# A two-block network on one core: buffers for expert weights given back at other times, the first expert's rows gathered in two halves, and a table of columns loaded first

## The chip, the core and the metric

The kernel runs on one core of a Trainium2 chip. The core has a matrix engine (PE, whose weight loads show as PEld), a vector engine (DVE), a scalar engine (ACT), a general engine (POOL) and a sequencer (SP) that mostly issues transfers; 16 DMA engines carry what SP, ACT and POOL issue, each issuer on a queue of its own. The metric is the device time of one execution in microseconds (us), compared with the kernel before.

## The reference, cut to what matters

Input x is 512 rows of 1024 float32 values. Two blocks follow one another; the change lies in the first.

```python
def first_block(x, ...):
    h = rmsnorm(x, norm1_g)
    p = h @ w_in                                 # 1024 -> 1536: LRU input, gate, Fourier input
    c = centred_depthwise_conv(p[..., :512], conv_w, conv_b)
    y_lru = gelu(p[..., 512:1024]) * (rglru(c, forward) + rglru(c, backward))
    y_four = fourier_mix(p[..., 1024:])
    x = x + concat([y_lru, y_four]) @ w_out
    x = x + expert_choice_moe(rmsnorm(x, norm2_g), w_router, w_gate, w_up, w_down)
    return rmsnorm(x, normf_g)

def expert_choice_moe(h, w_router, w_gate, w_up, w_down):
    aff = softmax(h @ w_router)                  # 16 experts
    gate, idx = top_k(aff of each expert, 64)    # each expert takes its 64 best rows
    xin = h[idx]
    eo = (silu(xin @ w_gate) * (xin @ w_up)) @ w_down   # 1024 -> 2048 -> 1024
    return scatter_add(gate * eo, idx)
```

Each expert has 24 MB of weights, read once; all 16 have 402 MB. The second block (attention, a state-space part, gates) has little weight beside that and is left as it is.

## The kernel before

The program is written engine by engine, with semaphores between them; every area of the on-chip memory is placed by hand (`area`), and areas share addresses where their times of use don't meet.

The first block projects x (weight units 0 to 7, each split into a high and a low part by ACT and DVE), runs the LRU and Fourier parts, and multiplies by w_out in four units, 8 to 11, in that order. ACT copies a unit's high part (`weights_hi`, L1265), DVE subtracts it for the low part (`weights_lo`, L1721), and only then PE starts on it (`split`). PE then transposes x (`turned`), computes the router's logits (`routed`, L782; `logits`, L878), and DVE and ACT make the softmax `aff`. The first expert's 64 rows are found ahead of all others: PE spreads its scores (`row0`, L885), DVE counts for each row how many are larger (L1954, four instructions; the mask `earlier`, 128x896, breaks ties) and makes the selection matrix `sel`; PE multiplies the rows by it into bank 0 (`gather`, L907), ACT copies the result (`first_rows`, L1404), PE transposes it in four pieces (L924), DVE scales it (`gathered`) into `xinT`, and the first expert starts (L961: gate and up; L1019: down). `busy(n)` gives PE products that nobody reads (L712). The ranks of the other experts are found by eight rounds on DVE (`top_scores`, L1948 and L1949).

An expert's weights come in 12 pieces of 2 MB: `m` 0 to 7 alternate gate and up, 8 to 11 are down. Pieces 0 to 11 of the first expert go to six `wide` areas, three `early` areas, one `lent` (piece 5) and one `extra` (piece 10) area, and the last piece, in halves, to the first `wide` area as PE gives it back. From then on nine areas are a ring: each later load waits on SP until PE has used the piece that stood there (`unit_used`). SP issues in program order, so a wait holds back all loads behind it. `load(11, ...)` is the fourth w_out unit; it waits for `gt_free`, the end of the LRU scans. The early areas lie where other data lie in the first block: pieces 8 and 9 wait for the router's logits and for `sel_ready`.

ACT issues the constants `cst` first and the table `cols` (gains, biases, router weights, 210 KB) after the first tile's deviation (L1238). DVE waits for `cols` ahead of normalising the fourth tile of x (L1755, L1759), and PE for that tile ahead of its last transposes.

Of the kernel before, what the change touches and what calls it, by code (L numbers as in the profile page):

```python
# [31 lines left out]
ALU = mybir.AluOpType  # L32
# [3 lines left out]
P = 128  # L36
# [101 lines left out]
def build(nc, x, cols_d, cst_d, wbd_d, w_in, dft_s, earlier_d, w_out, w_gate, w_up, w_down, gf_d, w_in2, relp,  # L138
          bc_d, w_glu, w_ao, w_so, w_out2, gfin_d, out, u_dram, y_dram, x_dram, l_dram):
    with ExitStack() as ctx:  # L140
# [36 lines left out]
        hbias = area("hbias", ends["stat"], 4 * CT + 3 * KT)  # L177
        kpos = area("kpos", ends["hbias"], 2 * CT)
        kneg = area("kneg", ends["kpos"], 2 * CT)
        eps = stat[:, 63:64]  # L180
        slot_row = area("slot_row", ends["kneg"], 1, dtype=mybir.dt.uint32)
# [12 lines left out]
        ring.append(area("ring12", ends["conv"], UNIT))  # L194
        ring_r.append(area_r("ring12_r", ends["conv"], UNIT))
        hi_b1 = [ring_r[9], ring_r[5], ring_r[11], area_r("hi_out", ends["conv"] + UNIT, UNIT)]
        squares = area("squares", ends["lrux"], D)
        earlier = area("earlier", ends["squares"], S + (TT - 1) * P)
        assert ends["earlier"] <= ends["conv"]
# [5 lines left out]
        swapped = area("swapped", max(ends["fold"], ends["sin_part"]), S)  # L205

# [29 lines left out]
        late = [area(f"early{i}", ends["eo"] + i * WIDE, WIDE) for i in range(EARLY - 1)]  # L236
        early += late[::-1]
        score = area("score", ends[f"early{EARLY - 2}"], S, parts=NE)
        rank = area("rank", ends["score"], S, parts=NE)
        top = area("top", ends["rank"], 8, parts=NE)  # L240
        xT = [area("xT_a", ends["mixT"], KT // 2, S), area("xT_b", ends["gt"], KT // 2, S)]
# [38 lines left out]
        gfb = area("gfb", ends[f"early{EARLY - 2}"], D)  # L280
# [110 lines left out]
        jobs.add("scoreT", 2)  # L391
        jobs.add("posT", 5)

        jobs.uses[0] += 2
        jobs.told[0] += 2
# [152 lines left out]
        def _(sp):  # L548
# [138 lines left out]
        def _(pe):  # L687
# [193 lines left out]
            busy(1)  # L881
# [9 lines left out]
            busy(2)  # L891
# [36 lines left out]
            def expert(e, turn, r, final=False):  # L928
# [23 lines left out]
                bank_free(0, 0 if first else -1)  # L952
                for b in range(1, 5):
                    bank_free(b, 0)
                for m in range(KT):
# [272 lines left out]

# [1235 lines left out]
```

## Time and profile before

| | |
|---|---|
| median of three runs | 1475.09 us (1473.03 to 1475.29) |
| the profiled execution | 1474.67 us, of which 1472.9 us are the span from its first to its last instruction |
| granted PE clock, mean | 0.996 of full speed |
| PE busy | 1375.2 us, 93% of the span |
| DVE, ACT, POOL busy | 546.5, 339.3, 115.3 us |
| DMA moved | 467.31 MB, mean 317 GB/s |
| chain that ended last | PE 60%, DMA 32%, DVE 4%, ACT 2% |

Each time below is counted from the span's start. A row of the chain of waits gives start, length and what the end of the program hung on just then; a row of the timeline gives start, length, engine, line, operation, output and inputs, and in brackets the idle time before it and what ended that. Busy shares are averages over very different stages: DMA is nearly idle from 30 to 83 us and full for most of the experts.

### The profile page before, as it was taken

The numbers are of one execution on the slowest core, as the hardware profiler recorded it, in microseconds if no ns is written. First come the engines' busy times: TensorE is split into PE (matmuls) and PEld (weight loads), VectorE is DVE, ScalarE is ACT, GpSimd is POOL, SyncE is SP. The second block draws the span as 40 slices with busy tenths as digits, with TensorE's granted clock in tenths as the row PEclk, the third lists the DMA queues.
The fourth block names the chain that finished last, engine by engine and source line by source line (L and its number), as shares of the span: only waits on it lengthen the run. The fifth ranks groups of instructions, "written<-read, shape, count | busy, mean of one in ns | idle before, by whom it ended". The sixth has DMA issues, their size and how long they took to land.

```text
span 1472.9 us, 16602 instructions
## 1 busy us (share of the span) xinstructions
PE 1375.2 (93%) x6689; PEld 743.8 (51%) x6689; DVE 546.5 (37%) x964; ACT 339.3 (23%) x548; POOL 115.3 (8%) x190
## 2 busy tenths in 40 slices
PE   7999899999998898988988989989899999999997
PEld 6778433343333332332323323324378777888876
DVE  6676612121121121111211211113268588756663
ACT  5893110010000010010000100103042365533332
POOL 0000000000000000000000000001022314550000
PEclk9999999999999999999999999999999999999999
DMA  9048899999999999999999999999976123354231
GB/s 322 22 161 337 332 426 405 428 427 426 428 429 429 429 428 428 429 430 428 429 428 429 430 429 428 427 428 429 405 244 156 58 88 90 92 163 141 89 112 57
DMA packets 67827, 467.31 MB, mean 317 GB/s; under 512 B 5760, under 2 KB 30592, under 8 KB 42688
## 3 DMA queue, kind: packets, MB, share of 16 engines
q1 hardware_dynamic: 62864, 454.71, 75.1%
q0 software_dynamic: 4624, 11.44, 3.0%
q8 instruction: 36, 0.59, 0.2%
q10 hardware_dynamic: 288, 0.45, 0.1%
q14 instruction: 15, 0.12, 0.0%
HBM read 458.49 MB, written 7.05 MB: 316 GB/s over the span
## 4 chain that ended last, share of the span: by engine, by line
PE 60%; DMA 32%; DVE 4%; ACT 2%; issue 2%; DVEq 0%; POOL 0%; ACTq 0%
PE bank L961 13%; DMA wide<-in_w_up 11%; PE bank L1019 10%; PE bank L720 8%; PE bank L722 8%; DMA wide<-in_w_down 8%; PE bank L721 8%; DMA early<-in_w_up 8%; DMA early<-in_w_down 6%; PE bank L907 3%; PE bank L1057 2%; PE bank L989 1%; DVE nrm L1724 1%; PE bank L1105 1%; PE bank L1133 1%
## 5 line engine op out<-in xcount | busy, mean ns | idle before, releaser
L961 PE MATMUL bank<-wide,xinT 128*64 128x512 f32 x1376 | 307.2, 596 | 41.8 <-DMA wide<-in_w_up 23.1
L961 PEld LDWEIGHTS bank<-wide,xinT 128*64 128x64 f32 x1376 | 96.3, 137 | 247.9 <-issue 170.7
L961 PE MATMUL bank<-early,xinT 128*64 128x512 f32 x656 | 148.9, 601 | 21.7 <-DMA early<-in_w_up 11.3
L1724 DVE SCALAR_TENSOR_TENSOR th<-th,bank 128x512 f32<-128x512 f32 x32 | 20.6, 684 | 389.3 <-ACT th L1429 389.3
L1019 PE MATMUL bank<-wide,actT 128*64 128x512 f32 x656 | 145.1, 595 | 3.8 <-issue 3.4
L720 PE MATMUL bank<-hT_lo,ring_r 128*128 128x512 f32 x352 | 138.6, 394 | 1.4 <-ACT gt L1297 1.1
L722 PE MATMUL bank<-hT_hi,ring_r 128*128 128x512 f32 x352 | 137.1, 389 | 0.0
L721 PE MATMUL bank<-hT_hi,ring_r 128*128 128x512 f32 x352 | 137.0, 389 | 0.0
L1429 ACT ACTIVATE th<-bank 128x512 f32<-128x512 f32 x32 | 17.4, 595 | 478.6 <-PE bank L961 478.6
L1721 DVE TENSOR_TENSOR ring_r<-ring,ring_r 128x2048 fp32r<-128x2048 f32 (+1 forms) x40 | 89.5, 2236 | 58.3 <-ACT ring_r L1265 57.8
L961 PEld LDWEIGHTS bank<-early,xinT 128*64 128x64 f32 x656 | 46.2, 138 | 122.4 <-issue 80.8
L1019 PEld LDWEIGHTS bank<-wide,actT 128*64 128x64 f32 x656 | 50.4, 137 | 91.7 <-issue 80.3
L1721 DVE TENSOR_TENSOR xinT<-bank,cols 128x512 f32<-128x512 f32 x16 | 11.1, 691 | 209.6 <-PE bank L924 209.6
L1265 ACT ACTIVATE ring_r<-ring 128x2048 fp32r<-128x2048 f32 x37 | 70.8, 1914 | 58.7 <-PE bank L722 31.5
L1019 PE MATMUL bank<-early,actT 128*64 128x512 f32 x352 | 77.9, 594 | 2.3 <-issue 1.8
L720 PEld LDWEIGHTS bank<-hT_lo,ring_r 128*128 128x128 f32 x352 | 66.1, 188 | 20.5 <-issue 5.4
L722 PEld LDWEIGHTS bank<-hT_hi,ring_r 128*128 128x128 f32 x352 | 66.1, 188 | 13.9
L721 PEld LDWEIGHTS bank<-hT_hi,ring_r 128*128 128x128 f32 x352 | 66.1, 188 | 13.3
L1721 DVE TENSOR_TENSOR nrm<-nrm,bank 128x512 f32<-128x512 f32 x112 | 68.2, 680 | 6.5 <-PE bank L1057 6.5
L1617 POOL TENSOR_SCALAR stat<-stat 128x1 f32<-128x1 f32 x4 | 0.8, 188 | 810.0 <-ACT act L1420 809.7
L907 PE MATMUL bank<-xres,sel 128*64 128x512 f32 x256 | 59.4, 607 | 2.1 <-issue 2.1
L1057 PE MATMUL bank<-eo,gselT 64*128 64x512 f32 x240 | 56.8, 600 | 1.0
(423 smaller groups left out, 1660.0 us busy)
## 6 DMA issues: line engine op xcount, KB each, us to landing
wide<-in_w_gate SPq DMA_DIRECT2D x43, 2048.0 KB, 39.0
wide<-in_w_up SPq DMA_DIRECT2D x42, 2048.0 KB, 38.6
wide<-in_w_down SPq DMA_DIRECT2D x39, 2048.0 KB, 38.4
early<-in_w_up SPq DMA_DIRECT2D x21, 2048.0 KB, 38.7
early<-in_w_down SPq DMA_DIRECT2D x21, 2048.0 KB, 38.5
early<-in_w_gate SPq DMA_DIRECT2D x20, 2048.0 KB, 40.2
ring<-in_w_in SPq DMA_DIRECT2D x25, 1024.0 KB, 5.3
ring<-in_w_out SPq DMA_DIRECT2D x8, 1024.0 KB, 4.9
```

The source lines that it names most:

```text
L720: pe.matmul(dst, a[0], b[1], start=first, stop=False)
L721: pe.matmul(dst, a[1], b[0], start=False, stop=False)
L722: return pe.matmul(dst, a[0], b[0], start=False, stop=last)
L907: last = pe.matmul(bank[b][CAP * q:CAP * q + CAP, :], sel[:, t, :], rows[:, t, 512 * q:512 * q + 512], start=(t == 0), stop=(t == TT - 1 a ...
L961: last = pe.matmul(bank[1 + 2 * (m % 2) + q // 2][o:o + 64, :], xinT[:, k, :], w[:, i, q * 512:(q + 1) * 512], start=(k == 0), stop=(k == ...
L989: last = pe.transpose(bank[5 + b][:, q * P:(q + 1) * P], act[:, b, q:4 * P:4], ident)
L1019: last = pe.matmul(bank[7][64 * n:64 * n + 64, :], actT[:, j // 2 * 4 + i, at:at + 64], w[:, i, n * 512:n * 512 + 512], start=(j == 0 and ...
L1057: pe.matmul(bank[b][:, :], gselT[64 * n:64 * n + 64, t, :], eo[64 * n:64 * n + 64, :], start=True, stop=True).then_inc(bank_full[b], 1)
L1265: act_e.activation(hi_of(unit), used(unit, ring[slot_of(unit)]), ACT.Copy).then_inc(w_hi, 1)
L1429: act_e.activation(th[:, b, :], bank[1 + b][:, :], ACT.Tanh, scale=0.5).then_inc(tanh_ready, 1)
L1721: return dve.tensor_tensor(out_, a, b, op)
L1724: return dve.scalar_tensor_tensor(out_, a, s, b, op0, op1)
```

## The change

- `cols` is issued by ACT right behind `cst`; DVE's first use of it moves behind the normalising of the fourth tile.
- `early1` (piece 8) and `ring12` (w_out's unit 11) move to other addresses. `load(11)` now also waits for the last LRU tile's high and low parts (`high_stands`, `both_stand`), and piece 8 is issued right behind it; piece 9 waits for `logitT`, no longer for `sel_ready`.
- `squares` and `earlier` now share addresses, so that the load of `earlier` moves from POOL's queue behind `lru_done` to ACT's queue behind the last sum of squares.
- The first gather runs in two halves of 256 columns, each with its own bank, copy, transposes and scaling; the first expert starts on the first half and waits for the second at piece 2.
- `busy(1)` and `busy(2)` become `busy(2)` and `busy(5)`. The scaled selection `gsel` of the first expert is made behind all rounds, whose scores now lie where it goes; one round instead of two stands ahead of the scaling.

The diff, cut to its core:

```diff
@@ areas
-        ring.append(area("ring12", ends["conv"], UNIT))
+        xT = [area("xT_a", ends["mixT"], KT // 2, S), area("xT_b", ends["mixT"] + KT // 2 * S, KT // 2, S)]
+        ring.append(area("ring12", ends["xT_b"], UNIT))
+        last_early = area("early1", ends["ring12"], WIDE)
-        squares = area("squares", ends["lrux"], D)
-        earlier = area("earlier", ends["squares"], S + (TT - 1) * P)
+        squares = area("squares", ends["early1"], D)
+        earlier = area("earlier", ends["early1"], S + (TT - 1) * P)
-        late = [area(f"early{i}", ends["eo"] + i * WIDE, WIDE) for i in range(EARLY - 1)]
-        early += late[::-1]
+        early += [last_early, area("early0", ends["eo"], WIDE)]
...
@@ sync
             sp.wait_ge(gt_free, CT)
+            high_stands(sp, f"lru{CT - 1}")
+            both_stand(sp, f"lru{CT - 1}")
             load(11, w_out_m[:, 2:4, :], D)
+            load_first(8)
             sp.wait_ge(unit_used, 9)
...
             sp.wait_ge(*jobs.end("logitT"))
-            load_first(8)
+            load_first(9)
             sp.wait_ge(*jobs.end("logits"))
             load_expert(0, LENT, lent, lent_full)
-            sp.wait_ge(sel_ready, 1)
-            load_first(9)
@@ tensor
-            busy(1)
+            busy(2)
             pe.wait_ge(aff_ready, 1)
...
-            busy(2)
+            busy(5)
             pe.wait_ge(normed, 2 * TT)
...
             pe.wait_ge(sel_ready, 1)
-            pe.wait_ge(bank_read[0], moe_uses[0] - 2)
-            gather()
-            pe.wait_ge(bank_read[0], moe_uses[0] - 1)
-            gathered_transposes(first_rows)
+            half = CAP * 4
+            for part in range(2):
+                b = start(f"rows{part}")
+                for t in range(TT):
+                    for q in range(2):
+                        last = pe.matmul(b[CAP * q:CAP * q + CAP, 0:half], sel[:, t, :],
+                                         xres[:, t, 512 * q + half * part:512 * q + half * part + half],
+                                         start=(t == 0), stop=(t == TT - 1))
+                finish(f"rows{part}", last)
+            for part in range(2):
+                was_read(pe, f"rows{part}")
+                b = start(f"rowsT{part}")
+                for j in range(2):
+                    last = pe.transpose(b[:, j * P:(j + 1) * P], first_rows[:, half * part + j:half * part + half:2], ident)
+                finish(f"rowsT{part}", last)
             expert(0, None, 0)
@@ scalar
             act_e.dma_start(cst, cst_d).then_inc(cst_in, 16)
+            act_e.dma_start(cols, cols_d).then_inc(cols_in, 16)
...
-                    if t == 0:
-                        act_e.dma_start(cols, cols_d).then_inc(cols_in, 16)
...
+            act_e.wait_ge(square_sum, 2 * TT)
+            act_e.dma_start(earlier, earlier_d).then_inc(earlier_in, 16)
             copy_out("logitT", logT, bank[jobs.bank("logitT")][:, 0:P])
@@ gpsimd
-            pool.wait_ge(lru_done, CT)
-            pool.dma_start(earlier, earlier_d).then_inc(earlier_in, 16)
@@ vector
-                if t == TT - 1:
-                    dve.wait_ge(cols_in, 16)
-                    link(dve.tensor_scalar(kneg, col("lam", 0, 2 * CT), -1.0, None, ALU.mult))
-                    tt(kneg, kneg, col("lam", 0, 2 * CT), ALU.max).then_inc(halves, 1)
...
+            dve.wait_ge(cols_in, 16)
+            link(dve.tensor_scalar(kneg, col("lam", 0, 2 * CT), -1.0, None, ALU.mult))
...
-            gated(0).then_inc(gsel_ready, 1)
             was_read(dve, "scoreT")
-            top_scores(range(2))
-            dve.wait_ge(bank_full[0], moe_told[0])
-            gathered()
-            top_scores(range(2, CAP // 8))
+            top_scores(range(1))
+            first_gathered(0)
+            first_gathered(1)
+            top_scores(range(1, CAP // 8))
...
+            dve.wait_ge(pos_ready, 1)
+            gated(0).then_inc(gsel_ready, 1)
```

On SP, this is the order of loads between the projections and the first expert, before (a buffer's number is part of its name; `ring_97` is w_out's unit 11, `early_138` takes piece 8, `early_137` piece 9):

```order
L606 DMA wide_76<-in_w_up 128x4096 [waits unit_used]
L606 DMA extra<-in_w_down 128x4096
L559 DMA ring_97<-in_w_out 128x2x1024 [waits gt_free]
L606 DMA wide_77<-in_w_gate 128x4096 [waits unit_used]
L606 DMA wide_75<-in_w_up 128x4096 [waits unit_used]
L606 DMA wide_74<-in_w_gate 128x4096
L606 DMA wide_78<-in_w_gate 128x4096 [waits unit_used]
L606 DMA early_136<-in_w_up 128x4096 [waits unit_used]
L606 DMA early_138<-in_w_down 128x4096 [waits bank_full1]
L606 DMA lent<-in_w_up 128x4096 [waits bank_full2]
L606 DMA early_137<-in_w_down 128x4096 [waits sel_ready]
```

And with the change (`early_99` takes piece 8, `early_143` piece 9):

```order
L608 DMA wide_76<-in_w_up 128x4096 [waits unit_used]
L608 DMA extra<-in_w_down 128x4096
L561 DMA ring_97<-in_w_out 128x2x1024 [waits lo_ready,hi_ready,gt_free]
L608 DMA early_99<-in_w_down 128x4096
L608 DMA wide_77<-in_w_gate 128x4096 [waits unit_used]
L608 DMA wide_75<-in_w_up 128x4096 [waits unit_used]
L608 DMA wide_74<-in_w_gate 128x4096
L608 DMA wide_78<-in_w_gate 128x4096 [waits unit_used]
L608 DMA early_142<-in_w_up 128x4096 [waits unit_used]
L608 DMA early_143<-in_w_down 128x4096 [waits bank_full1]
L608 DMA lent<-in_w_up 128x4096 [waits bank_full2]
```

Piece 8 moved up by six loads, and the load of unit 11 got two more waits, with all later loads behind it.

On ACT, with the change, this stands between the last tile of x after w_out and the first expert's rows:

```order
L1265 ACTIVATE xT_a<-bank 128x4x128 [waits bank_full7,bank_read0]
L1411 ACTIVATE squares,stat<-xres 128x1024 [waits square_sum]
L1416 DMA earlier<-in_earlier 128x896 [waits square_sum]
L1265 ACTIVATE logT<-bank 128x128 [waits bank_full1]
L1419 ACTIVATE aff<-aff 128x4x16 [waits soft_in]
L1265 ACTIVATE score<-bank 16x512 [waits bank_full2]
L1265 ACTIVATE first_rows<-bank 128x256 [waits bank_full0]
L1265 ACTIVATE first_rows<-bank 128x256 [waits bank_full6]
```

The load of `earlier` is new in that place, and the copy of 128x512 became two of 128x256.

On PE, from the router's logits to the first expert's weights, with the change:

```order
L881 MATMUL bank<-cst,logT 128x128 [waits bank_read2,bank_read1]
L715 MATMUL bank<-cst 128x384 x2
L888 MATMUL bank<-cst,aff 128x128 [waits bank_read4,aff_ready]
L892 MATMUL bank<-cst,aff 16x128 [waits bank_read2]
L715 MATMUL bank<-cst 128x384 x5
L1074 MATMUL bank<-xres,sel 64x256 [waits bank_read0,sel_ready,normed]
L1074 MATMUL bank<-xres,sel 64x256 [waits bank_read6]
L1082 MATMUL bank<-cst,first_rows 128x128 [waits bank_read5,bank_read0]
L1082 MATMUL bank<-cst,first_rows 128x128 [waits bank_read7,bank_read6]
L969 MATMUL bank<-wide_73,xinT 64x512 [waits bank_read3,bank_read4,bank_read2,moe_full0,bank_read1,bank_read5]
```

Before, eight products of 64x512 into one bank and four transposes stood there behind a filler of two; the first expert now waits for bank 5, the first half.

## Rows read from the trace of the kernel before

**Rows 1.** Windows: busy time of each engine, granted clock, DMA share, GB/s.

```profile
core 0: us, PE busy (x) PEld busy (x) DVE busy (x) ACT busy (x) POOL busy (x), PEclk, DMA share, GB/s
172.00:182.00 10.00, 10.00 (x50) 3.31 (x48) 9.12 (x18) 0.00 (x0) 0.00 (x0) 1.00 0.90 324
224.00:230.00 6.00, 6.00 (x32) 2.07 (x30) 1.04 (x2) 0.00 (x0) 0.00 (x0) 1.00 0.76 284
230.00:400.00 170.00, 168.82 (x796) 64.99 (x794) 27.74 (x45) 11.56 (x21) 0.00 (x0) 1.00 1.01 428
```

**Rows 2.** Chain of waits, in order of time: start, length, what.

```profile
6.24 6.21 DMA cols<-in_cols
12.96 0.76 DVE nrm L1759
...
162.71 5.37 PE bank L907 x16
...
168.75 0.76 PE bank L924 x4
169.60 0.70 DVE xinT L1721
170.35 17.39 PE bank L961 x80
...
198.53 3.43 PE bank L907 x16
...
369.13 32.40 DMA early<-in_w_up
```

**Rows 3.** Timeline of ACT, 9.3 to 13 us: the fourth tile's deviation.

```profile
10.54 0.29 ACT L1236 ACTIVATE stat<-stat 128x1 f32<-128x1 f32 x1
```

**Rows 4.** Timeline of DVE, ACT and PE around w_out's unit 11.

```profile
127.44 1.48 DVE L1721 TENSOR_TENSOR mix_lo<-mixT,hT_hi 128x512 fp32r<-128x512 f32 x2
128.09 1.90 ACT L1265 ACTIVATE hi_out<-ring 128x2048 fp32r<-128x2048 f32 x1
130.03 2.29 DVE L1721 TENSOR_TENSOR ring_r<-ring,hi_out 128x2048 fp32r<-128x2048 f32 x1 [1.12 <-ACT hi_out L1265]
138.24 0.40 PE L721 MATMUL bank<-hi_out,mix_lo 128*128 128x512 f32 x1
```

**Rows 5.** DMA issues of w_out's unit 9 (83 us) and unit 11 (113 us): last is us to landing.

```profile
ring<-in_w_out SPq DMA_DIRECT2D x1, 1024.0 KB, 4.8
ring<-in_w_out SPq DMA_DIRECT2D x1, 1024.0 KB, 6.4
```

**Rows 6.** Timeline of ACT, DVE and PE, 153 to 163 us.

```profile
153.86 0.21 ACT L1393 ACTIVATION_READ_ACCUMULATOR squares<-xres 128x1 f32 x1
159.00 0.75 DVE L1954 SCALAR_TENSOR_TENSOR counted<-bank,aff,earlier 128x512 f32<-128x512 f32 x1 [0.82 <-PE bank L885]
159.16 1.46 PE L712 MATMUL bank<-cst 128*128 128x384 f32 x4
162.18 0.43 DVE L1721 TENSOR_TENSOR sel<-stat,cst 128x256 f32<-128x256 f32 x1
```

**Rows 7.** DMA issues of cols (6.24), earlier (127.82), gfb (207.82); queues 9.5 to 12, then 211.5 to 217.5.

```profile
cols<-in_cols ACTq DMA_DIRECT2D x1, 210.5 KB, 6.2
earlier<-in_earlier POOLq DMA_DIRECT2D x1, 448.0 KB, 8.6
gfb<-in_gf POOLq DMA_DIRECT2D x1, 512.0 KB, 11.1
q10 hardware_dynamic: 144, 0.22, 26.0%
q1 hardware_dynamic: 135, 1.95, 76.9%
q0 software_dynamic: 126, 0.51, 23.8%
```

**Rows 8.** Windows around the first gather, columns as in rows 1.

```profile
163.80:167.20 3.40, 3.40 (x10) 1.20 (x8) 2.29 (x6) 0.00 (x0) 0.00 (x0) 0.50 1.00 429
```

More of the change, by code:

```diff
@@ L235, in build @@
         early = [area(f"early{EARLY - 1}", ends["nrm"], WIDE)]
-        late = [area(f"early{i}", ends["eo"] + i * WIDE, WIDE) for i in range(EARLY - 1)]
-        early += late[::-1]
[L238 to L241, printed above, removed]
+        early += [last_early, area("early0", ends["eo"], WIDE)]
+        assert ends["early0"] <= ends["ring12"]
+        score = area("score", ends["sel"], S, parts=NE)
+        rank = area("rank", ends["gsel"], S, parts=NE)
         qT = area("qT", 0 * UNIT, CT, S)
@@ L391, in build @@
         jobs.add("scoreT", 2)
+        for part in range(2):
+            jobs.add(f"rows{part}", (0, 6)[part])
+            jobs.add(f"rowsT{part}", (5, 7)[part])
         jobs.add("posT", 5)
-        jobs.uses[0] += 2
-        jobs.told[0] += 2
         moe_uses, moe_told = list(jobs.uses), list(jobs.told)
@@ L949, in arrived @@
                     return moe_ring[n % MOE_RING]
-                bank_free(0, 0 if first else -1)
+                if first:
+                    was_read(pe, "rowsT0")
+                else:
+                    bank_free(0, -1)
                 for b in range(1, 5):
@@ L955, in expert @@
                 for m in range(KT):
+                    if first and m == 2:
+                        was_read(pe, "rowsT1")
                     w = arrived(m).rearrange("p (i n) -> p i n", i=2)
@@ L1060, in _ @@
             pe.wait_ge(sel_ready, 1)
[L1061 to L1064 removed]
+            half = CAP * 4
[7 more added lines that the diff above has]
+                finish(f"rows{part}", last)
+            for part in range(2):
+                was_read(pe, f"rows{part}")
[3 more added lines that the diff above has]
+                finish(f"rowsT{part}", last)
             expert(0, None, 0)
@@ L1400, in _ @@
             copy_out("scoreT", score, bank[jobs.bank("scoreT")][0:NE, :])
-            act_e.wait_ge(bank_full[0], moe_told[0] - 1)
-            act_e.activation(first_rows, bank[0][:, :], ACT.Copy).then_inc(bank_read[0], 1)
+            half = CAP * 4
+            for part in range(2):
+                copy_out(f"rows{part}", first_rows[:, half * part:half * part + half],
+                         bank[jobs.bank(f"rows{part}")][:, 0:half])
             full(act_e, "posT")
@@ L1516, in _ @@
                             full(act_e, f"ssm{CT - 1}")
-                        read(name, act_e.activation(dst, src, ACT.Tanh, scale=0.5, bias=hbias[:, 24 + j:25 + j]))
+                        read(name, act_e.activation(dst, src, ACT.Tanh, scale=0.5, bias=hbias[:, KT + j:KT + 1 + j]))
                 if i % 2 == 1 and i < HEADS:
@@ L1936, in gated, with first_gathered @@
                           aff[:, :, bass.ds(e, 1)].unsqueeze(3).to_broadcast([P, TT, 2, CAP]), ALU.mult)
+            def first_gathered(part):
+                full(dve, f"rowsT{part}")
+                js = slice(2 * part, 2 * part + 2)
+                read(f"rowsT{part}",
+                     tt(xinT.rearrange("p (q j) c -> p j q c", j=4)[:, js],
+                        bank[jobs.bank(f"rowsT{part}")][:, 0:2 * P].rearrange("p (j q c) -> p j q c", j=2, q=2),
+                        col("g2w", 0, KT).rearrange("p (q j) -> p j q", j=4)[:, js].unsqueeze(3)
+                        .to_broadcast([P, 2, 2, CAP]), ALU.mult))
             def gathered():
```

30 lines of the change are left out of this document (16 added, 14 removed).

## The prediction

> **What bounds the kernel now.** I read the busy shares by slices of the page first, then the chain of waits, then windows of the DMA, then the timeline of the stretches that the diff touches. The chain shows three stages. Up to the first expert it runs through PE, ACT and DVE, with one transfer in it: the table of columns lands at 12.45 us (6.24 + 6.21) [rows 2]. From 170.35 us PE works through the first experts out of what stands in the buffers, and from 369 us on PE waits for each piece of weights [rows 2]: an expert's twelve pieces of 2.1 MB cost the DMA 12 x 4.9 = 58.8 us at the 428 GB/s that it moves when full [rows 1], and PE needs less. So the experts end when the DMA ends, and that is fixed by the last moment at which it was not full, plus the bytes left. The windows show two such stretches behind the start of the experts: 172 to 182 us (324 GB/s, so 2.4 us of 10 lost) and 224 to 230 us (284 GB/s, 2.0 us lost); behind 230 us it is full [rows 1]. In the second stretch SP waits until PE has used the first piece of the second expert. That moment is PE's and follows the start of the first expert without a stall between. Hence the rule for all that follows: what moves PE's start on the first expert (170.35 us) moves the end by as much; what only fills the DMA earlier is lost again in the two gaps. The second block runs behind the last piece and only shifts.
>
> **The areas given back earlier.** Pieces 8 and 9 come earlier, but PE has no wait for a weight ahead of 369 us, so this alone is worth nothing. It costs two things.
>
> First, w_out's unit 11. Its load went out at the end of the scans; now it waits for the last low part, which ends at 127.44 + 1.48 = 128.92 us [rows 4]. SP holds nothing ahead of it, so the DMA has run dry by then, as when unit 9 was loaded, which landed 4.8 us after its issue [rows 5]; so unit 11 lands at 133.8. ACT's copy (1.90) and DVE's subtraction (2.29) follow: 138.0 us. PE's first product with it starts at 138.24 [rows 4]. The slack of 5.9 us (130.03 + 2.29 against 138.24) is all used, and the cost is 0. Bounds: the same load took 6.4 us under other loads [rows 5], which would cost 1.6; no gain is possible. Behind it on SP stand pieces 8, 2, 3 and 4 of the first expert, whose own waits are over by then. None is needed ahead of the first expert.
>
> Second, these loads now stand in one heap: 1.05 MB and four times 2.1 MB are released at 129 us and last until 130 + 9.44/0.428 = 152 us; piece 6 (released as PE starts unit 11, at 138) adds 4.9, and pieces 7, 9 and the lent one, released by PE's next steps, follow before it is through. The DMA is full from 130 to 152 + 4 x 4.9 = 172 us.
>
> **The load of `earlier`.** It used to be issued by POOL at 127.8 us, 22 us ahead of need. Now ACT issues it when the last sum of squares has ended, at 153.86 + 0.21 = 154.1 us, and DVE needs it at 159.00 [rows 6]: it has 4.9 us, in a full DMA. Nothing in the trace is that very transfer; the nearest rows are three [rows 7]. `cols`, from the same queue beside other loads, 210 KB: 6.2 us. `earlier` itself on POOL's queue beside two pieces: 8.6. `gfb`, 512 KB in rows of 4 KB beside expert pieces: 11.1. So the bounds are 6.2 (late by 1.3) and 11.1 (late by 6.2); below them stands only the case that it is in time, a rival. I take it apart: all of `cols`'s packets lie between 9.5 and 12 us, so its first came at least 3.3 us after its issue. While `gfb` was moved, its queue had 126 packets and SP's 135 [rows 7], one for one; a row of 3.6 KB on each of the 16 engines so waits for a piece's row of 16 KB each time. `gfb`'s 128 rows took 6.0 us that way, and `earlier` has 128 rows too, a little shorter: 5.9. With 0.6 for the landing (an estimate from `cols`, through by 12 us at the latest and landed at 12.45) that makes 154.1 + 3.4 + 5.9 + 0.6 = 164.0 us, late by 5.0. It is nearest to `gfb`, by its rows, and shorter by the faster start.
>
> The Trainium skill ("DMA: Bandwidth & Descriptors", section on queues, rings and completion order) says that each DMA engine alternates between queues packet by packet; the packet counts above agree. The same page (the anatomy of one DMA) fits a transfer by 2.0 us plus its bytes over 436 GB/s. That would be about 3.1 us here, an estimate for a DMA with nothing else to do: by it `earlier` is in time and the sum becomes that of the first rival. `cols` and `gfb` took 6.2 and 11.1 us, so the trace does not agree for a full DMA.
>
> DVE waits for `earlier` ahead of its counting, and behind it are `sel`, the gather on PE, and so the first expert. From the start of counting to the gather it is 162.71 - 159.00 = 3.7 us: the gather starts at 167.7 instead of 162.71.
>
> **The fillers and PE's clock.** Before, PE ended its filler at 160.62 us and idled 2.1 us; 1.1 us into the gather the granted clock fell to half (1.2 GHz) and stayed there for 3.4 us [rows 8]. The gather took 5.37 us against 3.43 for that of the second expert [rows 2]. Four recorded products of filler take 1.46 us [rows 6], so `busy(5)`, ten of them, lasts from 159.16 to about 162.5: with `sel` in time the hole closes and the clock should hold. With `earlier` late PE idles from 162.5 to 167.7, longer than before, so I count the fall of the clock again: 3.4 us at half clock lose 1.7. Bounds: 0 (no fall, or a fall that ends ahead of the gather) and 2.6 (half as long again). The second product pair of `busy(2)`, 0.7, lies in PE's wait for the softmax and costs nothing.
>
> **The gather by halves.** Sixteen recorded products of half the width stay at 3.43 us in sum. Behind the last one stood a copy, four transposes (0.76), the scaling of 128x512 (0.70): 170.35 - (162.71 + 5.37) = 2.3 us [rows 2]. Now the first half's copy lies under the second half's products; two transposes (0.4) and a scaling of half the size (0.4) remain, with 0.1 of hand-over: 0.9. The second half is needed two pieces later, so it is hidden, as are DVE's seven remaining rounds and the scaled selection behind them, since PE asks for the ranks only after five pieces, 17.4 us into the expert [rows 2]. The two copies take ACT no longer than the one.
>
> **The table first.** The fourth tile's deviation stood at 10.54 + 0.29 = 10.83 us [rows 3], but DVE waited for the table until 12.45 and normalised at 12.96, behind two small instructions and a reciprocal [rows 2]. With the table there and the two moved behind, it could do so 0.2 to 0.3 us after the deviation, at 11.1: 1.9 earlier. The table's 0.21 MB now run beside the tiles and delay them by up to 0.5 us (0.21 over 0.428), half of which the engines' own pace hides. I take 1.65 (bounds 1.1 and 2.1). What follows to 77 us hangs on PE, ACT and DVE alone; the next weights land with over half a us to spare, so all of it shifts.
>
> **The sum.** From the counting (159.00) to the first expert it was 11.35 us. Now: late by 5.0, then 3.7 + 3.43 + 1.7 + 0.9 = 9.7, so 14.7; that is 3.4 more. Less 1.65 from the table, plus 0 for unit 11: +1.75 us. The profiled execution had 1474.67 us, 0.4 under the median of the three runs (1475.09): 1476.4 us.
>
> **The rivals.**
> - *`earlier` is in time.* For it: ACT's queue is otherwise empty and the page's fit. Against: both transfers beside full queues that are as large. Then the tail is 3.7 + 3.43 + 0.9 at full clock, 3.3 less than before, and with the table 4.9 less: 1469.8 us. Chance 0.17.
> - *It is late by 1 to 3 us* (bytes at `cols`'s pace), and the clock falls only in part: from 1.3 - 4.95 = -3.65 to 3.0 + 1.3 - 4.95 = -0.65 us, about 1472.5. Chance 0.13.
> - *Slower:* unit 11 is late besides. Its chain ends 0.2 us ahead of PE; from a landing of 5.0 us on each us is one of PE's, and nothing can take it back. At the 6.4 us of [rows 5]: +1.75 + 1.6 = +3.35, 1478.0 us. Chance 0.15.
> - *The change does nothing,* since the early pieces fill gaps that come back: that holds for the pieces, and is in the forecast; the table and the tail are on PE's path.
>
> **How the numbers follow.** The forecast has 0.55, with a range of its own from -0.2 to +3.4 us: `earlier` late by 3.6 to 6.2, the clock's loss 0.9 to 2.6, the table's bounds, not all at their ends at once. A measurement tells about 0.2% (2.95 us) from no change. Faster: 0.17 and half of the second case, 0.23. Slower: most of the third and the upper end of the forecast, 0.22. Same: 0.55. The range reaches from the first rival's edge (1470.0) to the third's with 0.5 us on top (1478.6).
>
> **What would show it.** After, DVE's first counting instruction waits for the DMA of `earlier` for some 5 us; the clock shows 0.5 behind the gather's start; DVE normalises the fourth tile near 11.3 us; `hi_out` is written at about 132 us (134 less the shift) without PE waiting; the DMA is full from 128 to 170 us and the gap some 54 to 60 us behind the first expert's start is still there. The prediction is wrong if `earlier` lands within 5 us, if the gap behind the second expert's start has gone (then the early pieces count), or if the w_in units of the first projection arrive too late for the shift.

## The result and the profile after

| | before | after |
|---|---|---|
| median (runs) | 1474.35 us (11, 1472.77 to 1476.71) | 1478.54 us (11, 1477.62 to 1479.30) |
| ratio, 95% interval | | 1.0030 (1.0022 to 1.0038) |
| profiled execution, span | 1474.67, 1472.9 | 1478.94, 1477.1 |
| granted PE clock, mean | 0.996 | 0.996 |

The change made the kernel 4.2 us slower. The forecast was 1476.4 us, no change that can be measured, so it missed on the slow side, by 2.1 us: the time lies at the upper edge of the range as stated (1478.6), and beyond the range of the forecast's own case (+3.4 us, 1478.1). The chain of waits of the kernel after (start, length, what the end hung on) has two pieces that [rows 2] has not, the transfer of unit 11 and a hole on PE:

```profile
127.34 4.88 DMA ring<-in_w_out
161.27 7.03 issue
168.29 5.22 PE bank L1074 x32
174.53 17.39 PE bank L969 x80
373.14 33.23 DMA early<-in_w_up
```

The first expert starts at 174.53 instead of 170.35, 4.18 us later, and the first wait for a weight has moved by 4.0. So the loss lies ahead of the first expert. The timeline of that stretch in the kernel after (DVE, PE and ACT apart; the bracket is the idle time before an instruction and what ended it):

```profile
11.15 0.75 DVE L1775 TENSOR_SCALAR nrm<-xres,stat 128x1024 f32<-128x1024 f32 x1
...
164.59 0.75 DVE L1983 SCALAR_TENSOR_TENSOR counted<-bank,aff,earlier 128x512 f32<-128x512 f32 x1 [7.69 <-DMA earlier<-in_earlier]
...
136.63 0.47 PE L723 MATMUL bank<-ring_r,hT_hi 128*128 128x512 f32 x1 [0.19 <-DVE ring_r L1741]
...
157.88 3.39 PE L715 MATMUL bank<-cst 128*128 128x384 f32 x10
168.29 5.22 PE L1074 MATMUL bank<-xres,sel 128*64 128x256 f32 x32 [7.03 <-issue]
...
140.40 1.06 ACT L1411 ACTIVATE squares<-xres 128x1024 f32<-128x1024 f32 x1 [6.24 <-DVE xres L1744]
...
152.82 0.33 ACTq L1416 DMA_DIRECT2D earlier<-in_earlier  x1
```

The first sum of squares in the kernel before:

```profile
141.71 1.06 ACT L1393 ACTIVATE squares<-xres 128x1024 f32<-128x1024 f32 x1 [11.71 <-DVE xres L1724]
```

Read it as a path. DVE normalises the fourth tile 1.81 us earlier than before [rows 2]; the shift of the whole front is 1.7 us until unit 11. There PE waits 0.19 us, and the first sum of squares is only 1.3 us earlier than before (140.40 against 141.71). The counting would have been due at 157.7; it starts at 164.59, behind the DMA of `earlier`, which was issued at 152.82. PE, through with its fillers at 161.27, idles for 7.03 us; the profile names no cause ("issue"), but by the code PE waits there for `sel`, which DVE ends at 168.20. Windows of the kernel after (PE, PEld, DVE, ACT, POOL busy; granted clock; DMA share; GB/s):

```profile
161.20:168.20 7.00, 0.07 (x1) 0.00 (x0) 3.46 (x9) 0.00 (x0) 0.00 (x0) 0.75 1.03 438
168.00:170.00 2.00, 1.71 (x8) 1.11 (x10) 1.61 (x4) 0.00 (x0) 0.00 (x0) 0.50 1.09 467
170.00:172.00 2.00, 2.00 (x14) 1.34 (x12) 0.00 (x0) 0.18 (x1) 0.00 (x0) 0.63 0.71 303
172.00:174.00 2.00, 1.96 (x18) 1.10 (x13) 0.00 (x0) 0.59 (x2) 0.00 (x0) 1.00 0.04 16
174.00:176.00 2.00, 1.97 (x10) 0.92 (x12) 1.86 (x5) 0.00 (x0) 0.00 (x0) 1.00 0.06 12
176.00:178.00 2.00, 2.00 (x12) 0.59 (x10) 1.90 (x5) 0.00 (x0) 0.00 (x0) 1.00 0.34 53
```

The clock is at half (1.2 GHz) from 164.6 to 171.5 us, over the last 3.6 us of the idle time and the first 3.2 us of the gather; before, it was over 3.4 us of the gather [rows 8]. The DMA stands nearly still from 172 to 178 us, where it lost 2.4 us before [rows 1]: the early pieces are paid for there. The queues of the kernel after from 156 to 164 us (q1 is SP's, q10 ACT's; packets, MB, share of the 16 engines), and the row of the load:

```profile
q1 hardware_dynamic: 203, 2.95, 86.7%
q10 hardware_dynamic: 143, 0.46, 14.4%
...
earlier<-in_earlier ACTq DMA_DIRECT2D x1, 448.0 KB, 11.7
```

The load took 11.7 us, though its packets filled the DMA engines for only 14.4% of those 8 us, 1.2 us.

### The profile page after: what moved, and what is told of

It is laid out like the page before. It is cut to its first block, busy times and chain, and to the rows that moved or that the text cites. A ratio compares the mean times of both kernels' runs of the same rounds, so it can differ in the third digit from the quotient of the medians.

```text
span 1477.1 us, 16657 instructions
## 1 busy us (share of the span) xinstructions
PE 1375.6 (93%) x6713; PEld 736.8 (50%) x6713; DVE 547.1 (37%) x965; ACT 339.8 (23%) x549; POOL 114.8 (8%) x189
## 4 chain that ended last, share of the span: by engine, by line
PE 56%; DMA 32%; DVE 5%; ACT 4%; issue 2%; DVEq 0%; POOL 0%; ACTq 0%; SPq 0%
DMA wide<-in_w_up 21%; PE bank L1027 12%; PE bank L969 11%; DMA early<-in_w_up 8%; PE bank L723 7%; PE bank L725 7%; PE bank L724 7%; PE bank L910 3%; DMA wide<-in_w_down 3%; PE bank L997 1%; PE bank L1065 1%; DVE ring_r L1741 1%; DVE nrm L1744 1%; ACT ring_r L1283 1%; ACT gt L1315 1%
## 5 line engine op out<-in xcount | busy, mean ns | idle before, releaser
L1741 DVE TENSOR_TENSOR xinT<-bank,cols 128x512 f32<-128x512 f32 (+1 forms) x17 | 11.2, 660 | 211.8 <-PE bank L927 207.4
L1463 ACT ACTIVATE eo<-bank 128x512 f32<-128x512 f32 x15 | 9.0, 597 | 208.7 <-PE bank L1027 208.7
```

What stands on the lines that cost most here:

```text
L1741: return dve.tensor_tensor(out_, a, b, op)
```

## The experiments

The theory: the mask `earlier` is late because ACT issues it into a DMA that is full of SP's pieces; PE's hole behind it lowers the clock; the rest of the change does what the prediction says. The rivals: the new order of the weights' loads costs the time, or one of the other edits does. The kernel before ran beside each set of four; its medians there were 1473.62, 1473.27 and 1473.87 us. None of these kernels leaves out any of the computation.

**1. The mask early, all else as changed.** `squares` gets a place of its own, so that the mask can be loaded earlier.

```diff
-        squares = area("squares", ends["early1"], D)
+        squares = area("squares", Z + 2 * UNIT // 2 + 32, D)
...
-            act_e.wait_ge(square_sum, 2 * TT)
-            act_e.dma_start(earlier, earlier_d).then_inc(earlier_in, 16)
...
+            pool.wait_ge(lru_done, CT)
+            loaded(pool, 11)
+            pool.dma_start(earlier, earlier_d).then_inc(earlier_in, 16)
             roots(8, TT)
```

> The changed kernel with the load of the mask `earlier` issued by POOL when w_out's unit 11 has landed (near 131 us), and `squares` moved to a dead stretch so that the two no longer share addresses. Theory (the whole loss is the late mask, and the clock that falls while PE waits for it): the counting starts about 1.3 us earlier than in the kernel before, no stall ahead of it; the clock stays at full in the gather, the stretch from counting to the first expert is 8.0 us (3.7 + 3.4 + 0.9) where before had 11.35; the first expert starts 4.6 us earlier than before, 8.8 us earlier than in the changed kernel: about 1469.8 us, ratio to before 0.997. Rival (the new order of loads or the other edits cost it, and the mask's lateness is only where the wait shows): the counting waits for something else, or the shift is taken back behind 170 us, and the time stays within 1.5 us of the changed kernel's 1478.5.

Measured: 1470.01 us (11 runs, 1469.14 to 1470.72), ratio to before 0.9978 (0.9969 to 0.9987). The timeline of this kernel:

```profile
158.45 0.75 DVE L1984 SCALAR_TENSOR_TENSOR counted<-bank,aff,earlier 128x512 f32<-128x512 f32 x1 [0.82 <-PE bank L888]
...
162.15 3.67 PE L1074 MATMUL bank<-xres,sel 128*64 128x256 f32 x32 [0.16 <-issue]
165.76 1.05 PE L1082 MATMUL bank<-cst,first_rows 128*128 128x128 f32 x4
166.85 5.37 PE L969 MATMUL bank<-wide,xinT 128*64 128x512 f32 x24
```

DVE now waits for PE's scores, not for the DMA; PE's hole is 0.16 us and the gather runs at full clock. From the counting to the first expert it is 8.40 us (8.0 foretold; 11.35 before). The theory holds: with this one edit the change becomes a gain, by the two ratios some 8 us under the kernel as changed. Its steps came out smaller than foretold: the counting starts 0.55 us earlier than before and not 1.3, for a reason that stands in the last section, and the first expert 3.5 us earlier and not 4.6.

**2. The table first, alone** (before, with the edits on `cols`: its issue, shown here, and the waits for it, DVE's moved behind the normalising of the fourth tile and ACT's behind its first copy).

```diff
             act_e.dma_start(cst, cst_d).then_inc(cst_in, 16)
+            act_e.dma_start(cols, cols_d).then_inc(cols_in, 16)
...
-                    if t == 0:
-                        act_e.dma_start(cols, cols_d).then_inc(cols_in, 16)
```

> The kernel before with one edit: the table of columns is issued right behind the constants, and DVE's two small instructions on it stand behind the normalising of the fourth tile. Theory: everything up to the first expert shifts by 1.7 us, as in the changed kernel up to 77 us, unit 11 lands as early as before in its own slack, and the first expert starts 1.7 us earlier: about 1472.7 us. Rival: the shift is eaten on the way (a transfer of weights that stands at a fixed time), the time is that of before, within 0.5 us.

Measured: 1472.47 us, ratio 0.9993 (0.9984 to 1.0002). In its profile the first sum of squares starts at 140.05, the counting at 157.34 and the first expert at 168.68, each 1.66 to 1.67 us ahead of before. So the shift is 1.67 where unit 11 comes as early as before; in the time it is 1.15 us, within the measurement's uncertainty of both 1.7 and none, so theory and rival are told apart by the profile alone.

**3. The mask late, alone** (before, with only the issue of the mask moved to ACT).

```diff
+            act_e.wait_ge(square_sum, 2 * TT)
+            act_e.dma_start(earlier, earlier_d).then_inc(earlier_in, 16)
             copy_out("logitT", logT, bank[jobs.bank("logitT")][:, 0:P])
...
-            pool.wait_ge(lru_done, CT)
-            pool.dma_start(earlier, earlier_d).then_inc(earlier_in, 16)
```

> The kernel before with one edit: the mask `earlier` is issued by ACT behind its last sum of squares, near 154 us, and not by POOL at 127.8 us; areas and order of the weights' loads are those of before. Theory (a mask issued that late comes late whatever the order of the pieces, since the DMA is full then in either kernel): it lands 10 to 12 us after its issue, the counting starts 5 to 7 us later than in before, the clock falls around the gather as before: 1479.5 to 1482 us. Rival (it was the heap of early pieces in the changed kernel that made it late): it lands within 6 us and the time is within 1.5 us of before.

Measured: 1478.22 us, ratio 1.0033 (1.0021 to 1.0044), the runs spread from 1476.23 to 1481.11. So the late issue costs 4.6 us by itself; but the profiled run (1476.85 us) shows less lateness than the kernel after, whose DVE waits 7.69 us. Here DVE waits 2.66 us, and the load lands 6.7 us after its issue. Its queues from 158 to 159 us:

```profile
q10 hardware_dynamic: 93, 0.29, 73.9%
q1 hardware_dynamic: 16, 0.18, 49.9%
```

In this one microsecond SP's queue moved 0.18 MB, less than half of what it moved in the same microsecond of the kernel after (0.38 of 0.47 MB), and the mask got 93 of its packets through. The DMA had stood still from 146 to 152 us in this order of loads, so only piece 7 stood ahead, and its end opened a gap. Theory and rival were each half right (the landing lies between their 10 to 12 us and 6): late issue makes it late, and how late depends on what else is queued.

**4. More filler.** The kernel as changed, with `busy(15)` in place of `busy(5)` ahead of the gather.

> The changed kernel with 30 filler products instead of 10 between the softmax and the gather, so that PE is busy nearly until the selection is there, while the mask is as late as in the changed kernel. Theory: the granted clock stays at full over the gather, and the stretch from its start to the first expert goes from 6.24 us to about 4.5: 1.7 us faster than the changed kernel, about 1476.8 us. Rival: the clock falls for another reason than PE's idleness, and the time is that of the changed kernel within 0.5 us.

Measured: 1476.36 us, ratio 1.0017 (1.0008 to 1.0026), some 2 us under the kernel as changed. The clock shows 1.00 in every window from 156 to 176 us, the gather takes 3.67 us instead of 5.22, and from its start to the first expert it is 4.70 us instead of 6.24 (169.23 to 173.93). The fall of the clock cost 1.54 us there. The timeline of this kernel:

```profile
169.23 3.67 PE L1074 MATMUL bank<-xres,sel 128*64 128x256 f32 x32 [0.63 <-issue]
```

**5. The mask alone in the DMA.** The kernel as changed, with one wait more on SP.

```diff
             sp.wait_ge(unit_used, 11)
+            sp.wait_ge(earlier_in, 16)
             load_first(6)
```

> The changed kernel with one more wait: SP issues piece 6 of the first expert, and all pieces behind it, only when the mask `earlier` has landed. The pieces issued before it are through by about 152 us, so the mask, still issued by ACT near 153 us, has the DMA to itself; the DMA stands idle for some 4 us in exchange, and pieces 6, 7, 9 and the lent one land about 5 to 15 us later than in the changed kernel, still ahead of their use. Theory (the late mask is a matter of the full DMA, and the early pieces are worth nothing): the mask lands 3 to 4 us after its issue and is in time for the counting, the clock holds in the gather, the first expert starts near 166 to 167 us, about 1470 us, as with the mask issued early. First rival (a load issued that late needs some 6 us in any case): the counting is 1 to 2 us late, 1471 to 1473. Second rival (pieces 6, 7, 9 are needed when the changed kernel has them): the time is 3 us or more above 1470 and PE waits for a piece in the first expert, or the DMA's idle time comes back at the end.

Measured: 1474.67 us (1473.81 to 1475.74), ratio 1.0008 (0.9999 to 1.0017). The mask landed 3.9 us after its issue, in time. The Trainium skill ("DMA: Bandwidth & Descriptors", anatomy of one DMA) has a fit of 2.0 us plus the bytes over 436 GB/s, measured on transfers that POOL issues. By it an estimate for these bytes is 3.1 us; this load of ACT's, with the DMA to itself, took 0.8 us more. The first expert starts at 166.75, as in experiment 1. Yet 4.7 us of that gain are gone (4.4 by the two ratios). The chain of waits of experiment 1 and of this kernel, the same piece:

```profile
365.46 32.21 DMA early<-in_w_up
```

```profile
365.36 37.44 DMA early<-in_w_up
```

PE reaches its first wait at the same time and waits 5.2 us longer. The windows of this kernel:

```profile
150.00:152.00 2.00, 2.00 (x18) 1.75 (x16) 0.69 (x1) 1.20 (x3) 0.19 (x1) 1.00 0.81 344
152.00:154.00 2.00, 1.02 (x37) 0.97 (x40) 1.44 (x4) 1.41 (x3) 0.42 (x2) 1.00 0.00 0
154.00:156.00 2.00, 1.61 (x42) 1.21 (x32) 1.07 (x3) 0.28 (x1) 0.32 (x1) 1.00 0.68 227
156.00:158.00 2.00, 1.44 (x8) 0.69 (x7) 1.08 (x6) 0.26 (x1) 0.00 (x0) 1.00 0.03 11
...
172.00:178.00 6.00, 6.00 (x32) 2.00 (x30) 5.69 (x14) 0.00 (x0) 0.00 (x0) 1.00 1.01 431
220.00:224.00 4.00, 4.00 (x22) 1.34 (x18) 1.45 (x3) 0.00 (x0) 0.00 (x0) 1.00 1.01 426
224.00:226.00 2.00, 2.00 (x12) 0.73 (x10) 0.00 (x0) 0.00 (x0) 0.00 (x0) 1.00 1.03 442
```

and of experiment 1:

```profile
220.00:224.00 4.00, 4.00 (x22) 1.44 (x20) 1.55 (x3) 0.00 (x0) 0.00 (x0) 1.00 0.94 356
224.00:226.00 2.00, 2.00 (x12) 0.63 (x10) 0.00 (x0) 0.00 (x0) 0.00 (x0) 1.00 0.79 295
```

From 150 to 160 us the DMA moved 1.66 MB here (170 and 161 GB/s in the two halves) and 4.31 in experiment 1 (442 and 419): 2.65 MB, 6.2 us at 428 GB/s. Behind that it is full in this kernel without a gap, while in experiment 1 a gap of some 1.3 us is left at 220 to 226 us ((428 - 356) x 4 + (428 - 295) x 2, over 428). 6.2 less 1.3 is 4.9 us, and 4.7 was measured. So the theory holds for the mask and the second rival holds for the end, by the last of its reasons: with PE that early the DMA has only 1.3 us to spare, and what a hole lasts beyond that comes back.

**6. Twice the rows.** The kernel as changed, with the mask in two transfers of half its columns.

```diff
-            act_e.dma_start(earlier, earlier_d).then_inc(earlier_in, 16)
+            for n in range(2):
+                part = slice(448 * n, 448 * n + 448)
+                act_e.dma_start(earlier[:, part], earlier_d[:, part]).then_inc(earlier_in, 16)
...
-            dve.wait_ge(earlier_in, 16)
+            dve.wait_ge(earlier_in, 32)
```

> The changed kernel with the mask loaded by two transfers of half its columns each, 256 rows of 1.8 KB in place of 128 of 3.6 KB, the same bytes from the same queue. Theory (in a full DMA the mask goes one row for one row of a piece, so its time goes by rows, not bytes): the second half lands about 4.5 to 5 us later than the whole did, the counting waits some 12 us, about 1483 us. Rival (the time goes by the bytes, or by a wait at the start): the landing and the time stay within 1 us of the changed kernel's 1478.5.

Measured: 1483.30 us, ratio 1.0065 (1.0051 to 1.0078). The two transfers land 11.2 and 16.3 us after their issue, and DVE waits 12.63 us. The first, half the bytes in as many rows as the whole mask had, took about as long as the whole (11.7); the second came 5 us later. The 256 rows went through from 156.55 to 168.52 us, 12.0 us, where the 128 rows of the kernel after took 7.2. Rows and not bytes set the time of this load.

**7. The mask in the pieces' queue.** The kernel as changed, with the same load behind the same sum of squares, issued by SP ahead of piece 7.

```diff
             sp.wait_ge(unit_used, B1_UNITS)
+            sp.wait_ge(square_sum, 2 * TT)
+            sp.dma_start(earlier, earlier_d).then_inc(earlier_in, 16)
             load_first(7)
...
-            act_e.wait_ge(square_sum, 2 * TT)
-            act_e.dma_start(earlier, earlier_d).then_inc(earlier_in, 16)
```

> The changed kernel with the mask issued by SP and not by ACT, when the last sum of squares has ended, ahead of piece 7: as late as in the changed kernel and into the same full DMA, but in the queue of the pieces. Theory (it is the alternation with another queue, row for row, that stretches the mask over 7 us): in SP's queue it stands only behind piece 6, which is through near 157 us, and its own 0.46 MB take some 1.1 us; it lands at 157.5 to 159 us, the counting is 0 to 1 us late, PE's hole ahead of the gather stays short, and the first expert starts near 167: 1470 to 1471.5 us. Rival (a full DMA makes it late whatever the queue): it lands after 162 us, and the time is 1475 us or more.

Measured: 1471.53 us, ratio 0.9985 (0.9976 to 0.9994). Timeline, and the queues from 157 to 158 us:

```profile
159.94 0.75 DVE L1983 SCALAR_TENSOR_TENSOR counted<-bank,aff,earlier 128x512 f32<-128x512 f32 x1 [2.20 <-DMA earlier<-in_earlier]
```

```profile
q1 hardware_dynamic: 115, 0.42, 107.6%
```

The load landed 6.2 us after its issue and not 11.7, with 115 packets through in one microsecond, though the DMA was as full: its 128 rows went through in 2.7 us (156.76 to 159.48) and not in 7.2. It is 1.4 us late (2.20 less the 0.82 that DVE waits for PE anyhow), a little more than foretold. So a full DMA as such doesn't make the mask late; what drew its rows apart in the kernel after is the alternation with SP's queue. The gain has a second part, which this edit doesn't tell from the first: the mask now stands ahead of piece 7, which SP issues at 154.07 us and not at 149.74. Behind that piece in the same queue it would have come some 4.9 us later (an estimate from the 428 GB/s of [rows 1]).

**8. Piece 8 late again** (the kernel as changed, with `load_first(8)` moved ahead of `load_first(9)`).

> The changed kernel with piece 8 of the first expert issued where the kernel before issues it, behind the router's transposes and ahead of piece 9, and not behind w_out's unit 11. Theory (an early piece is worth nothing in itself and its 4.9 us of DMA are only moved; the DMA is still full when the mask is issued): mask as late as in the changed kernel within 1 us, first expert's start and the time within 0.7 us of the changed kernel's 1478.5. Rival a (the heap behind unit 11 is what makes the mask late): the mask lands about 5 us sooner, and the time falls by 4 us or more. Rival b (the early piece is worth something later): the time rises by 1 us or more with the same start of the first expert.

Measured: 1478.72 us (5 runs, 1476.09 to 1478.79); the profiled one is the shortest of them, with the mask landed after 10.6 us and the first expert at 173.59, 1.1 and 0.9 us earlier than in the profile of the kernel after and so just outside the theory's bounds. By the median the theory holds: 4.9 us of transfer moved, nothing lost or won that can be told.

**9. Pieces 8 and 9 late, with the mask early** (experiment 1 with both issued where the kernel before issues them).

> The kernel with the mask issued early by POOL, with pieces 8 and 9 of the first expert issued where the kernel before issues them (behind the router's transposes, and behind the selection). Theory: near 151 us the DMA then stands still for some 1.4 us, and the kernel with the early mask has 1.5 us of spare DMA time left behind 220 us (its windows from 220 to 226 us move 356 and 295 GB/s of 428), so the first expert starts at the same time and nothing or a few tenths are lost: 1470.0 to 1470.6 us. Rival (the early pieces have a worth of their own of about a piece, 4.9 us less the spare 1.5): 1472 us or more, with a longer first wait of PE for the DMA near 365 us.

Measured: 1470.38 us (1469.29 to 1472.07). The first expert starts at 166.77. By the medians the early pieces are worth 0.4 us, within what the runs scatter.

**10. The gather whole, with the mask early** (experiment 1 with the gather, copy, transposes and scaling of the kernel before).

> The kernel with the mask issued early by POOL, with the first expert's gather whole, as in the kernel before, and not by column halves. Theory (the copy of the first half lies under the second half's products): the stretch from the gather's start to the first expert is 5.9 us (3.5 + 2.3) in place of 4.7 us, so 1.2 to 1.4 us longer: about 1471.3 us. Rival (spare time behind it takes it up): 1470.0 within 0.4 us.

Measured: 1470.92 us (1470.53 to 1471.26), 0.9 above experiment 1. In its timeline, from the gather to the expert:

```profile
161.37 3.65 PE L909 MATMUL bank<-xres,sel 128*64 128x512 f32 x16 [0.16 <-issue]
165.71 0.75 PE L926 MATMUL bank<-cst,first_rows 128*128 128x128 f32 x4 [0.69 <-ACT first_rows L1405]
167.31 3.22 PE L963 MATMUL bank<-wide,xinT 128*64 128x512 f32 x14 [0.85 <-DVE xinT L1723]
```

That is 5.94 us against 4.70: the halves are worth 1.24 on the path, and PE's two waits (0.69 and 0.85) are what they remove.

**11. Less filler, with the mask early** (experiment 1 with `busy(2)` in place of `busy(5)`).

> The kernel with the mask issued early by POOL, with 4 filler products ahead of the gather, as the kernel before has them, in place of 10. Theory (PE idles some 2 us ahead of the gather, and the granted clock falls to half in it): the stretch from the gather's start to the first expert is 1.7 us longer than with 10, about 1471.8 us. Rival (the clock in the gather doesn't hang on the fillers): 1470.0 within 0.5 us.

Measured: 1471.73 us, three runs from 1469.3 to 1470.1 and eight from 1471.3 to 1472.4. In the profiled one, of the second kind, PE idles 2.09 us ahead of the gather, the clock is at 0.64 and 0.51 in the windows from 162 to 166 us, and the gather takes 5.36 us against 3.67. The theory holds for that run; the three short ones suggest that the clock doesn't fall every time, which only their times and their mean clock (0.999) speak for.

**12. More filler in the kernel before** (`busy(5)` for `busy(2)`, nothing else).

> The kernel before with one edit: 10 filler products ahead of the gather in place of 4. Theory (in the kernel before PE's idle 2 us let the clock fall in the gather in a part of the executions only, which is why its times stand in two groups near 1472.2 and 1474.4): the clock holds, the first expert starts 1.9 us earlier than in the profile of before, and the runs stand in one group near 1472.3, 1.0 to 1.9 us under the median of before. Rival (the two groups have another cause): two groups again, and the median of before within 0.5 us.

Measured: 1473.17 us (1472.06 to 1475.23), ratio 0.9998 (0.9989 to 1.0007). In the profiled run the gather takes 3.65 us at full clock and the first expert starts at 168.75, 1.6 us ahead of before; but the runs don't stand in one group, and the median is only 0.7 under that of before. Inconclusive: the fillers hold the clock in the one run seen; what spreads the others is open.

## Why the prediction missed

Its rule held within 1.9 us, and its mechanisms did; terms of the sum were too small. Of the 2.4 us between the +1.75 foretold and the +4.18 at the first expert, the lateness of the mask has 1.9, unit 11 0.4 and the stretch behind the gather's start 0.2.

- **What moves PE's start on the first expert moves the end as much.** The start moved by +4.18 us, the span by +4.2. In the experiments it held to 1.9 us, save in number 5, where the DMA was held back; several spans came out about 1 us lower than the start says (experiment 1: -4.8 and -3.5). That difference arises late, where PE waits for weights: in experiment 1 the third expert still starts 3.6 us earlier than before, the last one 4.65. What makes it is open. It has a limit that the prediction didn't state: it holds while gaps are left behind the start. Experiment 1 came within 1.3 us of that limit.
- **`earlier` late by 5.0: the step that failed.** It was late by 6.9 us (164.59 against 157.7), outside the bounds of 1.3 to 6.2: the load took 11.7 us and not the 9.9 of its terms. The wait for the first packet was right (3.4 foretold; it started at 156.36, 3.5 after the issue). The term for the rows was not: it took one packet of a piece for each row and 6.0 us for 128 rows from `gfb` [rows 7], so 5.9 here; the mask's rows took 7.2, from 156.36 to 163.54. In that time q1 moved 158 rows of 16 KB beside the mask's 128, 1.23 for one, 2.59 MB in place of the 2.1 that 128 of them make. (The 203 and 143 packets of the view above are those of a longer window, small packets among them.) The price was read short as well: `gfb`'s rows lasted from 211.6 to 218.0 us, 6.4, past the end of the window in [rows 7]. From the last row to the landing it was 1.0 us in place of 0.6. Experiments 6 and 7 bear out the mechanism; only the size was off, and why it was more than one row for one is open.
- **Unit 11 costs 0: too small by 0.37.** The landing was foretold well (4.8 us; 4.88 measured), and so were copy and subtraction. The slack was read off the wrong product: [rows 4] shows PE's first product with the high part, at 138.24; the low part, which comes last, is used one product earlier, at 138.01 in the kernel before:

```profile
138.01 0.39 PE L720 MATMUL bank<-ring_r,hT_hi 128*128 128x512 f32 x1
```

The spare 0.2 us weren't there. The shift falls from the 1.67 us of experiment 2 to 1.3. The rival "Slower" (1478.0 us) comes near the measured time, but by luck: its unit 11 costs 1.6.
- **The table, 1.65:** 1.7 us until unit 11 in the kernel after and in experiment 2, right. In the profiles of experiments 1, 4, 5, 7 and 9 the first product of the projection comes only 0.8 to 1.0 us earlier than before, under the bound of 1.1, because PE's clock rose later there (last section). The sum has no term for that.
- **The clock, 1.7 lost, and the tail of 0.9:** foretold 3.43 + 1.7 + 0.9 = 6.03 us from the gather to the expert, 6.24 measured, 1.54 of it the clock by experiment 4. Near: 4.70 at full clock are 0.4 more than the 4.33 foretold, and the clock's 1.54 are 0.16 less.
- **The early pieces worth nothing:** right (experiments 8 and 9), and the gap behind the second expert's start is still there, at 230 to 234 us.

The sum with the measured terms: 6.9 late, 3.70 to the gather, 6.24 to the expert are 16.8 us against 11.35, so 5.5 more; less 1.3 of shift is 4.2. The rival "`earlier` is in time", 1469.8 us, is near what experiment 1 gives (1470.01), so the rest of the change is a gain. That the two agree so well is in part luck: the rival's sum has the first expert 4.9 us earlier, experiment 1 has it 3.5 earlier, and what it gains beyond that comes late, as said above.

## What to carry to other kernels

Sharing an address can move a load's issue later, and a small load with many short rows that is issued beside a full queue can take by its rows, not by its bytes: here 0.46 MB took 11.7 us from another queue, 6.2 in the same queue ahead of the next piece, 3.9 alone. Look for each transfer that an edit moves at who stands in the other queues then, and put a late small load into the full queue itself, ahead of the next large one, or find another place for what it waits on. When a stretch ahead of a DMA-bound stage gets shorter, ask how much idle time the DMA has left; here holding one back for 6.2 us with 1.3 us to spare cost 4.7. And look at where PE's clock rose before a difference of a microsecond between two profiles is put down to an edit.

## What the runs showed that was not expected

The front is not the same in each execution of the same code. PE's transposes of the first tiles run at 6 to 7 products per microsecond at first and at 9 to 10 later, and the turn comes at 11 us in the kernel after and only at 13 us in experiment 1, whose code is the same up to there. Windows of the kernel after, and then of experiment 1:

```profile
10.00:11.00 1.00, 1.00 (x7) 1.00 (x6) 0.58 (x2) 0.97 (x4) 0.00 (x0) 1.00 1.11 350
11.00:12.00 1.00, 1.00 (x10) 0.82 (x8) 0.95 (x3) 0.94 (x1) 0.00 (x0) 1.00 1.11 349
12.00:13.00 1.00, 1.00 (x9) 0.81 (x8) 0.17 (x1) 0.61 (x2) 0.00 (x0) 1.00 1.10 348
```

```profile
11.00:12.00 1.00, 1.00 (x6) 1.00 (x5) 0.96 (x3) 0.95 (x1) 0.00 (x0) 1.00 1.11 349
12.00:13.00 1.00, 1.00 (x7) 1.00 (x6) 0.17 (x1) 0.00 (x0) 0.00 (x0) 1.00 1.09 346
```

The granted clock of 1.00 in these rows says nothing about the first microseconds. The trace's first record of the clock starts at 11.04 us in the kernel after and at 13.24 us in experiment 1, at full level; ahead of it there is none, and the view shows 1.00 all the same. The products tell it: in both profiles PE runs them without a pause from 7.5 us on, 0.21 us from one to the next until that record and 0.11 behind it, waits for a tile apart. So PE began at half clock (1.2 GHz) and rose to full at 11 us in the one execution and at 13 us in the other. In every profile of this case the pace turns where the first record starts.

Where the clock rose by 11.5 us, the first product of the projection starts at 14.0 to 14.1 us (the kernel after, experiments 2, 6, 8 and 10); where it rose at 13.1 to 13.5, at 14.8 to 14.95 (experiments 1, 4, 5, 7 and 9); in experiment 11 it rose at 12.4, and the product starts at 14.5. The kernel before, whose DVE waits there for the table and PE for DVE, has it at 15.75 with the clock up at 13.6, and experiment 3 at 15.8 with the clock up at 10.8. So a single profile with the table first carries up to 0.9 us that no edit made. What decides the moment at which the clock rises stays open.
